# Five weight slabs of the last feed-forward block multiplied as fp32, unsplit

**Profiler page.** One profiled execution on the slowest core, in us unless ns is written; L12 is line 12 of the kernel. 1 busy time (PEld: TensorE's weight loads), 2 busy tenths in 40 slices (PEclk: granted clock), 3 DMA queues, 4 the chain that ended last, 5 costly groups with the idle time before them and its releaser, 6 DMA issues.

```text
span 610.7 us, 8089 instructions; the slowest of 8 cores (608.3 to 610.7 us)
## 1 busy us (share of the span) xinstructions
PE 580.1 (95%) x3189; PEld 432.6 (71%) x3189; DVE 494.3 (81%) x531; ACT 421.5 (69%) x489; POOL 9.0 (1%) x14
## 2 busy tenths in 40 slices
PE   8999999999999979999999899999999989788996
PEld 8899999999978747556656456656575575455663
DVE  2678877764578879888988898989779989999895
ACT  3665666643458767687775877777757579799874
POOL 1002000000000010000000000000000000000000
PEclk9999999999999999999999999999999999899999
DMA  8999999755579646999999999999999999999910
GB/s 251 328 290 336 331 326 341 276 209 208 206 248 336 214 167 215 318 321 348 343 346 341 326 340 348 337 348 338 325 340 345 346 343 336 331 332 347 345 55 17
DMA packets 27254, 180.10 MB, mean 295 GB/s; under 512 B 4813, under 2 KB 5135, under 8 KB 5585
## 3 DMA queue, kind: packets, MB, share of 16 engines
q1 hardware_dynamic: 27217, 179.59, 87.1%
HBM read 179.31 MB, written 0.26 MB: 294 GB/s over the span
## 4 chain that ended last, share of the span: by engine, by line
PE 70%; DVE 17%; ACT 8%; DMA 3%; issue 2%; SPq 0%; ACTq 0%; DVEq 0%
DVE w_lo L769 13%; PE bank L1200 13%; PE bank L1202 13%; PE bank L1201 13%; PE bank L1405 11%; ACT w_hi L446 5%; PE bank L1407 5%; PE bank L1361 5%; PE bank L1474 3%; DMA raw<-weights 3%; PE bank L1363 2%; PE bank L1319 2%; PE bank L1267 1%; PE bank L1264 1%; ACT L451 1%
## 5 line engine op out<-in xcount | busy, mean ns | idle before, releaser
L769 DVE TENSOR_TENSOR w_lo<-raw,w_hi 128x2048 fp32r<-128x2048 f32 x167 | 377.7, 2287 | 37.6 <-ACT w_hi L446 36.7
L446 ACT ACTIVATE w_hi<-raw 128x2048 fp32r<-128x2048 f32 x167 | 314.2, 1909 | 12.1 <-PE bank L1202 8.9
L1200 PE MATMUL bank<-w_hi,x_parts 128*66 128x512 f32 (+3 forms) x288 | 112.5, 390 | 0.9 <-DVE w_lo L769 0.9
L1202 PE MATMUL bank<-w_hi,x_parts 128*66 128x512 f32 (+3 forms) x288 | 111.6, 388 | 0.0
L1201 PE MATMUL bank<-w_lo,x_parts 128*66 128x512 f32 (+3 forms) x288 | 111.6, 388 | 0.0
L1405 PE MATMUL bank<-x_parts,w_hi 128*128 128x388 f32 x352 | 103.2, 364 | 2.3 <-DVE w_lo L769 1.4
L1407 PE MATMUL bank<-x_parts,w_lo 128*128 128x194 f32 x352 | 89.3, 254 | 0.0
L1405 PEld LDWEIGHTS bank<-x_parts,w_hi 128*128 128x128 f32 x352 | 66.4, 189 | 2.9 <-DVE w_lo L769 1.6
L1407 PEld LDWEIGHTS bank<-x_parts,w_lo 128*128 128x128 f32 x352 | 67.3, 191 | 0.0
L1200 PEld LDWEIGHTS bank<-w_hi,x_parts 128*66 128x66 f32 (+1 forms) x288 | 40.3, 140 | 25.4 <-DVE w_lo L769 2.1
L1202 PEld LDWEIGHTS bank<-w_hi,x_parts 128*66 128x66 f32 (+1 forms) x288 | 40.1, 139 | 25.2
(11 more groups left out here) (181 smaller groups left out, 594.6 us busy)
## 6 DMA issues: line engine op xcount, KB each, us to landing
raw<-weights SPq DMA_DIRECT2D x169, 1024.0 KB, 14.1
x<-xT SPq DMA_DIRECT2D x1, 776.0 KB, 7.1
sgu_gain<-sgu_gb SPq DMA_DIRECT2D x1, 512.0 KB
spatial_E<-sgu_wT SPq DMA_DIRECT2D x1, 264.0 KB
outT<-x SPq DMA_DIRECT2D x2, 128.0 KB, 2.0
spatial_M<-sgu_wT SPq DMA_DIRECT2D x1, 136.1 KB
p_raw<-pT SPq DMA_DIRECT2D x1, 132.0 KB
cst<-consts SPq DMA_DIRECT2D x1, 68.0 KB
```

The source lines that it names most:

```text
L446: nc.scalar.activation(w_hi[:, n % RING, :], raw[SLOT[n]][:, :], ACT.Copy).then_inc(hi_ready, 1)
L769: nc.vector.tensor_tensor(w_lo[SLOT[n]][:, :], raw[SLOT[n]][:, :], w_hi[:, s, :].bitcast(F32), ALU.subtract).then_inc(lo_ready, 1)
L1200: nc.tensor.matmul(out, a_hi, w_hi[:, n % RING, c], start=start, stop=False)
L1202: return nc.tensor.matmul(out, a_lo, w_hi[:, n % RING, c], start=False, stop=stop)
```

**Timings so far.**

| what | value |
|---|---|
| median of 3 runs | 613.28 us (612.9 to 613.71) |
| profiled execution | 612.48 us, span of its slowest core 610.7 us |
| busy share of the span | PE 95%, DVE 81%, ACT 69% |
| first product of the block on PE (core 7) | 503.65 us |
| starts of the eleven `turn_inner` on PE | 515.34, 522.57, 528.46, 533.59, 538.68, 543.78, 548.89, 553.99, 559.09, 564.18, 569.28 us |
| PE waits in front of them, 502 to 570 us | 7.5 us in 8 waits, the longest 2.6 us, all on `o_pack` of DVE L774 |
| next run of splits on DVE | 571.74 us, 15.50 us, 7 slabs |
| DMA share | 1.00 from 570 to 580 us, 0.21 from 580 to 590 us, 0.00 from 590 to 600 us |

**Computes.**

```python
def swiglu(x, w_gate, w_up, w_down):
    return (jax.nn.silu(x @ w_gate) * (x @ w_up)) @ w_down
...
        ff2 = swiglu(x, ffn_w_gate[i, 1], ffn_w_up[i, 1], ffn_w_down[i, 1])
        x = layer_norm(ALPHA * x + 0.5 * ff2, ln_g[i, 2], ln_b[i, 2])
        x = x + (p[i] @ ple_w_proj[i]) * jax.nn.sigmoid(x @ ple_w_gate[i])
```

**Patch.** In jobs 0, 1, 3, 6 and 9 the second slab is neither copied by ScalarE nor subtracted by VectorE. TensorE multiplies the raw f32 slab by the f32 x, four products of 64 x 512 into the top 64 rows of the job's bank. The ring of high parts and the semaphore counts are numbered over the split slabs alone.

```diff
+    DIRECT = {*(FIRST["up", 1, 1] + 2 * j + 1 for j in (0, 1, 3, 6, 9))}
+    SPLIT = [n for n in range(N_SLABS) if n not in DIRECT]
+    PARTS = [sum(m <= n for m in SPLIT) for n in range(N_SLABS)]
+
+    def ring(n):
+
+        return (PARTS[n] - 1) % RING
...
             def split_to(last):
                 for n in range(done[0], min(last + 1, N_SLABS)):
+                    done[0] = n + 1
+                    if n in DIRECT:
+                        continue
                     act.wait_ge(loaded[SLOT[n]], 16 * SLOT_LOAD[n])
-                    if n >= RING:
-
-                        act.wait_ge(slab_used, n - RING + 1)
-                    nc.scalar.activation(w_hi[:, n % RING, :], raw[SLOT[n]][:, :], ACT.Copy).then_inc(hi_ready, 1)
-                    done[0] = n + 1
+                    if PARTS[n] > RING:
+
+                        act.wait_ge(slab_used, SPLIT[PARTS[n] - 1 - RING] + 1)
+                    nc.scalar.activation(w_hi[:, ring(n), :], raw[SLOT[n]][:, :], ACT.Copy).then_inc(hi_ready, 1)
...
+            def direct_own_slab(n, b, refresh=None):
+
+                pe.wait_ge(loaded[SLOT[n]], 16 * SLOT_LOAD[n])
+                if refresh is not None:
+                    pe.wait_ge(xT_ready["O"][1], refresh)
+                for kk in range(PER):
+                    last = nc.tensor.matmul(bank[b][0:OWN, :], cols(x, PER + kk, "O"), raw[SLOT[n]][:, kk * HALF:(kk + 1) * HALF],
+                                            start=False, stop=kk == PER - 1, skip_group_check=True)
+                last.then_inc(slab_used, 1)
...
-                    packed_x_slab(n0 + 2 * j, 0, PACKED_UP_BANK[j % 3], refresh if j == 0 else None)
+                    second, b, r = n0 + 2 * j + 1, PACKED_UP_BANK[j % 3], refresh if j == 0 else None
+                    packed_x_slab(n0 + 2 * j, 0, b, r, PER if second in DIRECT else DT)
                     if j > 0:
                         make_whole(j - 1)
                     if j > 1:
                         turn_inner(j - 2)
-                    packed_x_slab(n0 + 2 * j + 1, 1, PACKED_UP_BANK[j % 3], refresh if j == 0 else None)
+                    if second in DIRECT:
+                        direct_own_slab(second, b, r)
+                    else:
+                        packed_x_slab(second, 1, b, refresh if j < 3 else None)
```

More of the change, by code:

```diff
@@ L766, in split_to @@
                 for n in range(done[0], min(last + 1, N_SLABS)):
-                    dve.wait_ge(hi_ready, n + 1)
-                    s = n % RING
+                    done[0] = n + 1
+                    if n in DIRECT:
+                        continue
+                    dve.wait_ge(hi_ready, PARTS[n])
+                    s = ring(n)
                     nc.vector.tensor_tensor(w_lo[SLOT[n]][:, :], raw[SLOT[n]][:, :], w_hi[:, s, :].bitcast(F32),
                                             ALU.subtract).then_inc(lo_ready, 1)
-                    done[0] = n + 1
             def low(dst, whole, high, signal):
@@ L1198, in three_passes @@
             def three_passes(out, a_hi, a_lo, n, c, start, stop):
-                nc.tensor.matmul(out, a_hi, w_hi[:, n % RING, c], start=start, stop=False)
+                nc.tensor.matmul(out, a_hi, w_hi[:, ring(n), c], start=start, stop=False)
                 nc.tensor.matmul(out, a_hi, w_lo[SLOT[n]][:, c], start=False, stop=False)
-                return nc.tensor.matmul(out, a_lo, w_hi[:, n % RING, c], start=False, stop=stop)
+                return nc.tensor.matmul(out, a_lo, w_hi[:, ring(n), c], start=False, stop=stop)
             def x_slab(n, s, banks, g, width=HALF, refresh=None):
                 per = SLAB // width
-                pe.wait_ge(lo_ready, n + 1)
+                pe.wait_ge(lo_ready, PARTS[n])
                 for kk in range(per):
@@ L1263, in weights_high @@
                 def weights_high():
-                    return nc.tensor.matmul(out[:, :], packed, w_hi[:, n % RING, c], start=start, stop=stop)
+                    return nc.tensor.matmul(out[:, :], packed, w_hi[:, ring(n), c], start=start, stop=stop)
                 def weights_low():
@@ L1276, in x_pack, with packed_x_slab @@
                 return x_parts[:, k, 0, 0:2 * OWN]
-            def packed_x_slab(n, s, b, refresh=None):
-                pe.wait_ge(lo_ready, n + 1)
+            def direct_own_slab(n, b, refresh=None):
[6 more added lines that the diff above has]
+                last.then_inc(slab_used, 1)
+            def packed_x_slab(n, s, b, refresh=None, end=DT):
+                pe.wait_ge(lo_ready, PARTS[n])
                 for kk in range(PER):
@@ L1289, in packed_x_slab @@
                         pe.wait_ge(x_lo_ready["O"][h], refresh)
-                    last = two_passes(bank[b], x_pack(k), x_parts[:, k, 0, 0:OWN], n, slice(kk * HALF, (kk + 1) * HALF), k == 0, k == DT - 1)
+                    last = two_passes(bank[b], x_pack(k), x_parts[:, k, 0, 0:OWN], n, slice(kk * HALF, (kk + 1) * HALF), k == 0, k == end - 1)
                 last.then_inc(slab_used, 1)
@@ L1360, in first_down @@
                         pe.wait_ge(wide_lo, k + 1)
-                    nc.tensor.matmul(out[:, 0:2 * WIN], w_hi[:, n % RING, c], first_o[:, k, :, :].rearrange("p s t -> p (s t)"),
+                    nc.tensor.matmul(out[:, 0:2 * WIN], w_hi[:, ring(n), c], first_o[:, k, :, :].rearrange("p s t -> p (s t)"),
                                      start=False, stop=False)
```

**Estimate beforehand.** A 5.10 us three-engine loop binds later jobs, direct ones TensorE at 5.9; first transpose at about 516.9, ten steps 53.9 us as before, last transpose 1.6 to 2 us later: 615.1 us, 8 in 10 between 612.8 and 617.4.

**Outcome.** The edit hardly moved the run time (+0.4%).

The changed kernel takes 615.99 us (median of 8 runs) against 613.11 us for the kernel before on the same chip: ratio 1.004, 95% interval 1.0024 to 1.0056, that is 1.5 to 3.4 us slower. Medians are of all executions; ratios leave out those in which one die of the chip ran slow, here one of the eight (670.31 us). The profiled execution took 615.07 us, with a span of 613.3 us on its slowest core.

The account below looks back on a forecast made before the run.

Parts of the forecast that it names:

- the loop, not VectorE's load, sets 5.10 us: Last feed-forward block, from the third job on: a loop through three engines, not one engine's load, binds the 5.10 us pitch.
- VectorE was full as well: VectorE in the last feed-forward block: also full, but taking 2.29 us from each of five second slabs doesn't shorten the pitch.
- fp32 takes four passes, about 3.5 us a slab: TensorE, direct slab: four passes per fp32 product, sixteen in all, about 3.5 us; a split slab takes 1.87 us.
- a direct job takes 5.9 us from transpose to transpose: TensorE, a job with a direct slab: 5.9 us between transposes, over the loop's 5.10; other jobs can't catch up.
- the lag behind it: Ten steps after the first transpose: about 0.5 us in all, as a late transpose comes right behind its bank's last product.
- jobs 0 and 1 delay the first transpose: Block's start, jobs 0 and 1 direct: the first transpose moves from 515.34 to about 516.9 us.
- the two slow steps before, of 7.2 and 5.9 us, are repaid: Ten steps after the first transpose: 53.9 us as before, the slow steps of 7.2 and 5.9 us being repaid.
- The strongest other way: Last feed-forward block: loop gives, only TensorE's 55 us count, block ends 3 us earlier, 610 us; any faster outcome had 0.12.

**Why the prediction was right.**

The prediction was 615.1 us, slower; 615.99 was measured. The main cause is shown: a slab multiplied as fp32 costs TensorE 3.59 us in place of 1.87, and from the third job on the work it spares the other two engines can't shorten a job, because a loop through the single transpose bank (transpose, ScalarE copy, ScalarE split and VectorE remainder of the next first slab, low part, next transpose) holds each split job at 5.10 us anyway. With a second bank, and nothing else changed, split jobs of the changed kernel fell to 4.35 us and the kernel to 609.37 us. With half of the fp32 products left out and the bank single, every job stayed at 5.10 us, and the kernel took 607.84 us: from the block's first product to its last transpose 4.5 us less than before, which is what the relief gives at the block's start, and 7.4 us less than with all fp32 products, which is what these cost. The difference is the loss, 2.9 us.

Point by point (a step runs from one job's transpose to the next):

- That the loop, not VectorE's load, sets 5.10 us: right, but by little. With two banks in the kernel before, VectorE ran without a gap at 4.93 us a job. "VectorE was full as well" was therefore off by 0.17 us a job, and the loop isn't all that keeps the change from paying: with two banks in both, the changed kernel is still slower, 609.37 us for 607.44.
- That fp32 takes four passes, about 3.5 us a slab: right, 3.59 measured (16 passes of 0.22 us). The Trainium skill's page "FP8 and Floating Point Precision", section "TensorE Precision Notes", says that true FP32 takes four passes through the array; the trace agrees, as two instructions of 0.45 us each for 512 columns, beside 0.23 us for fp32r.
- That a direct job takes 5.9 us from transpose to transpose: mis-sized, 6.08 to 6.10. So was the lag behind it: a total of 0.5 us was forecast for the late transposes, and 0.33 us was measured behind each of the three, since the ScalarE copy of the job's low rows, and the split queued after it, start only when the fp32 slab has ended. Together a late direct slab costs 1.3 us; with jobs 3, 6 and 9 alone direct the steps were 6.09 to 6.10 and 5.41 to 5.43 each time.
- That jobs 0 and 1 delay the first transpose: 1.98 us against 1.6 forecast (13.67 us after the block's first product, for 11.69). With half of the fp32 products left out it came at 10.25: the relief was worth 1.4 us there, the other half of the products cost 3.4.
- That the two slow steps before, of 7.2 and 5.9 us, are repaid: right in size, by a reason that the prediction didn't give. A backlog of remainders on VectorE held up the second transpose, and on six of eight cores TensorE's 2.6 us wait was followed by the lower clock (the dip). The direct slab of job 3 alone removes both: in a kernel with that one alone, step 1 took 5.12 us, and the whole 611.41 us, 0.2 to 0.4% faster than before.
- The strongest other way, that the loop gives way, TensorE's work alone counts and the kernel takes about 610 us, didn't come. It is what the changed kernel does with two banks: 609.37.

The sizes missed on one side: 1.8 us slower was forecast (615.1 against the 613.28 us known then), 2.88 us was measured by the medians, 2.45 by the ratio.

The account from the first product to the last transpose, by medians over the cores: first transpose +1.98, step 1 -2.11, nine further steps +3.96 over cores without the dip, the dip gone -0.95; in sum +2.88 us (65.75 to 68.63), beside 2.45 us by the ratio of times.

So the change wasn't slow in every part. Jobs 6 and 9 had nothing to give back for their 1.3 us each; jobs 0 and 1 and job 3 each bought the same 2 to 3 us, which is there once.

**What to carry to other kernels.**

Before moving work off an engine that looks full, follow the chain from one job to the same point of the next: if the pieces of a single pass add up to the pitch, it is a latency loop, and relief beside it doesn't shorten the pitch (here relief gave 4.5 us, but all of it at the block's start). Break the loop (here a second bank in the kernel before, 4.93 for 5.10 us a job and no wait behind the backlog at the start: 607.44 us) before lightening what runs beside it. Price the engine that takes the work over by its own job: a TensorE job of 4.35 us under a 5.10 us pitch has 0.75 us of room, and the 1.7 us more of an fp32 slab goes over it. Try such a change slab by slab, as parts that relieve the same wait don't add.

**What the runs showed of the hardware.**

In the kernel before, a wait of TensorE of 2.60 to 2.62 us was followed by products 0.43 us apart in place of 0.23 us on six of eight cores, with a granted clock of 0.56 over 521 to 528 us on one of them, and cost up to 2 us of one job (7.13 for 5.10 us). The two other cores had the same wait, 2.61 us, and stayed at the upper level, 2.4 GHz. In the changed kernel and the six others, where no wait in front of a transpose was over 1.01 us, the granted clock was 1.00 on all eight cores over 503 to 570 us. The Trainium skill's page "TensorE: Matmul & The Clock Gate", section "HAM oscillation — how this bites in real kernels", tells of idle gaps between bursts that put the clock back to the lower level, 1.2 GHz; the trace agrees in that, over this stretch, the drop came only behind the long wait, and shows that it isn't certain from core to core.
